# The last quarter of each FFN's down products by seven block products instead of eight

## What was changed

The plain rows and the second load of their weights are removed. The loop over quarters with seven products runs over all four. In the last quarter the product P = 2 moves behind P = 7, and `after_mm`, which queues work for the next stage, with it. The halo's statistic uses another PSUM bank, and the number of the weight tile from which the next stage's sums are made early is adapted.

```diff
@@ -34,7 +34,7 @@
     for p in range(NPAIR):
         out.append((tag + "g", p))
         out.append((tag + "u", p))
-    for n in list(range(9, 12)) + list(range(12)):
+    for n in range(12):
         out.append((tag + "d", n))
     return out
 
@@ -392,7 +392,7 @@
     nc = bass.Bass("TRN2", target_bir_lowering=False)
     x_d = nc.dram_tensor("xs", [2, 2, 128, 4096], F32, kind="ExternalInput").ap()
     xh_d = nc.dram_tensor("xh", [128, 1024], F32, kind="ExternalInput").ap()
-    wf_d = nc.dram_tensor("wf", [4 * NPAIR + 30, 128, 2048], F32, kind="ExternalInput").ap()
+    wf_d = nc.dram_tensor("wf", [4 * NPAIR + 24, 128, 2048], F32, kind="ExternalInput").ap()
     wm_d = nc.dram_tensor("wm", [NMIX, 128, 3072], F32, kind="ExternalInput").ap()
     gains_d = nc.dram_tensor("gains", [128, NGCOL], F32, kind="ExternalInput").ap()
     gattn_d = nc.dram_tensor("gattn", [128, 512], F32, kind="ExternalInput").ap()
@@ -760,7 +760,7 @@
                 sq_row(None, kc, "h")
 
         def halo_stat():
-            rh = norm_stats("h", 5)
+            rh = norm_stats("h", 1)
             for kc in range(8):
                 later(("h", "h"), lambda kc=kc: h_mul(None, kc, "h", G_MIX, rh))
 
@@ -976,7 +976,7 @@
             def dget(k):
 
                 while len(dn) < 3 * k + 3:
-                    dn.append(consume((tag + "d", ([9, 10, 11] + list(range(12)))[len(dn)])))
+                    dn.append(consume((tag + "d", len(dn))))
                 return dn[3 * k:3 * k + 3]
 
             def js(jg):
@@ -1001,38 +1001,16 @@
                 for lo, hi in ((0, 4), (4, 8), (8, 11)):
                     later(("T", P), lambda lo=lo, hi=hi: t_sum(o, a_, b_, lo, hi))
 
-            def plain_jg(k, t, jg, mid=None):
-                n = dget(k)[jg]
-                w = W[n % NSLOT]
-                for o in (3, 7):
-                    b = {3: 3, 7: 4}[o]
-
-                    def mm(e, o=o, b=b):
-                        for c, j in enumerate(js(jg)):
-                            for fh in range(2):
-                                inst = e.matmul(ps[b], lhsT=w[:, 2 * (o // 4) + fh, c * 128:(c + 1) * 128], rhs=A[:, j, 2 * fh + t, :],
-                                                start=(j == 0 and fh == 0), stop=(j == NPAIR - 1 and fh == 1))
-                        return inst
-                    S.op("pe", mm, reads=[w.k(2 * (o // 4) + fh, slice(0, NJ[jg] * 128)) for fh in range(2)]
-                         + [A.k(j, 2 * fh + t) for j in js(jg) for fh in range(2)], writes=[PB(b)])
-                    drain(3)
-                    if jg == 2:
-                        xadd(b, o, t)
-                        row(o, t, k > 0)
-                    if mid is not None and o == 3:
-                        mid()
-                tick()
-
             def dprod(dp, P, start, then=None):
                 b = 3 * (dp % 2) + {1: 0, 2: 0, 6: 1, 7: 1, 4: 1, 5: 2, 3: 2}[P]
                 wi, which = PROD[P]
-                ns_ = dget(1 + dp)
+                ns_ = dget(dp)
                 if P in (4, 5, 6, 7):
                     need(("T", P))
                 for jg in range(3):
                     n = ns_[jg]
                     if jg == 2:
-                        flush_pend(1 if (dp, P) == (2, 4) else 2)
+                        flush_pend(1 if (dp, P) == (3, 4) else 2)
                     if wi >= 4:
                         need(("w", n))
                     if wi == 2:
@@ -1078,7 +1056,7 @@
                     reads=[PB(b), xh.k(dp), xh.k(dp + 4)], writes=[xh.k(dp), xh.k(dp + 4)])
 
             def dsums(dp):
-                for n in range(base + 25 + 3 * dp, base + 28 + 3 * dp):
+                for n in range(base + 22 + 3 * dp, base + 25 + 3 * dp):
                     w_sums(n, not has_halo)
             jobs.extend(pre_jobs)
 
@@ -1088,58 +1066,48 @@
             t_sums(5)
             t_sums(6)
             dsums(0)
-            for jg in range(3):
-                plain_jg(0, 0, jg, (lambda: first_prod(0)) if jg == 2 and not has_halo else None)
-                if not has_halo:
-                    release(1)
-            if has_halo:
-                down_halo(0, 3, 5)
-                release(3)
             low_hook()
             t_sums(7)
             t_sums(4)
-            if has_halo:
-                first_prod(0)
-            for dp in range(3):
+            first_prod(0)
+            for dp in range(4):
                 b0 = 3 * (dp % 2)
                 if has_halo:
-                    down_halo(1 + dp, dp, 2 if dp == 1 else 5)
-                    for n in dget(1 + dp):
+                    down_halo(dp, dp, 2 if dp % 2 == 1 else 5)
+                    for n in dget(dp):
                         w_s3(n)
-                    if dp == 2:
+                    if dp == 3:
                         halo_sq()
-                dprod(dp, 2, False)
-                xadd(b0, dp, 1)
-                row(dp, 1)
+
+                def p2():
+                    dprod(dp, 2, False)
+                    xadd(b0, dp, 1)
+                    row(dp, 1)
+                if dp < 3:
+                    p2()
                 dprod(dp, 5, True)
                 xadd(b0 + 2, 4 + dp, 0)
-                if has_halo and dp == 2:
+                if has_halo and dp == 3:
                     halo_stat()
                 dprod(dp, 6, False)
                 xadd(b0 + 1, dp, 0)
-                if dp < 2:
+                if dp < 3:
                     dsums(dp + 1)
-                else:
-                    after_mm()
                 dprod(dp, 3, False)
                 xadd(b0 + 2, dp, 0)
                 row(dp, 0)
                 dprod(dp, 7, False)
                 xadd(b0 + 1, 4 + dp, 0)
                 row(4 + dp, 0)
-                if dp < 2:
+                if dp < 3:
                     first_prod(dp + 1)
                 else:
-                    plain_jg(4, 1, 0)
+                    after_mm()
+                    p2()
                 dprod(dp, 4, False)
                 xadd(b0 + 1, 4 + dp, 1)
                 row(4 + dp, 1)
                 release(3)
-            release(1)
-            for jg in range(1, 3):
-                plain_jg(4, 1, jg)
-                release(1)
-                flush_pend(2)
 
 
         def mixer(st, x, norm_t1, done0, done1):
@@ -1646,8 +1614,7 @@
                             if t == 1 and kc == 3:
                                 bg.append(h_sums()[0])
                     bg.extend(h_sums()[1:4])
-                    n = st_["consumed"] + 3
-                    later_sums.append(n)
+                    later_sums.append(st_["consumed"])
                 later_sums = []
                 fin_bg = []
 
```

## The program it belongs to

```python
def swiglu(h, w_gate, w_up, w_down):
    return (jax.nn.silu(h @ w_gate) * (h @ w_up)) @ w_down

def reference(x, ...):
    x = x + 0.5 * swiglu(rms_norm(x, ffn1_norm[l]), ffn1_w_gate[l], ffn1_w_up[l], ffn1_w_down[l])
    h = rms_norm(x, mix_norm[l])
    ...
    x = x + mixed @ w_out[l]
    x = x + 0.5 * swiglu(rms_norm(x, ffn2_norm[l]), ffn2_w_gate[l], ffn2_w_up[l], ffn2_w_down[l])
    return rms_norm(x, final_norm)
```

## The kernel as it stood

| | |
|---|---|
| time, median of 3 runs | 1190.84 us (1188.94 to 1191.68) |
| the profiled execution | 1188.67 us, span 1187.0 us on the slowest core |
| spans of the 8 cores | 1178.9 to 1187.0 us |
| granted TensorE clock, mean of each core | 0.987 to 0.993 |
| TensorE busy | 1110.0 us (94%), 5884 matmuls |
| VectorE busy | 749.0 us (63%), 1385 instructions |
| ScalarE busy | 478.7 us (40%) |
| chain that ended last | PE 83%, DMA 6%, DVE 4%, issue 3%, ACT 2% |

### Its profile

How to read it: one execution, slowest core, us unless ns; L and a number is a source line. 1 busy time by engine, 2 the same in 40 slices (tenths; PEclk the granted TensorE clock), 3 DMA queues, 4 the chain that set the end, 5 groups by cost and what they waited for, 6 DMA issues and landing times.

```text
span 1187.0 us, 18031 instructions; the slowest of 8 cores (1178.9 to 1187.0 us)
## 1 busy us (share of the span) xinstructions
PE 1110.0 (94%) x5884; PEld 513.5 (43%) x5884; DVE 749.0 (63%) x1385; ACT 478.7 (40%) x827; POOL 98.6 (8%) x182
## 2 busy tenths in 40 slices
PE   1499999899989999999999999999999999999994
PEld 0155555454444444444443344444444444444442
DVE  1446665745477785776678576583559687765834
ACT  3134444112355464444325444411255455444112
POOL 1000001002000000011001100110100001101100
PEclk9899999999999999999999999999999999999998
DMA  9325444725922139546539845475762036454554
GB/s 195 82 49 96 72 72 67 152 50 92 168 39 36 22 56 231 101 85 94 88 50 205 163 72 94 69 160 87 123 109 37 18 54 107 73 103 70 83 96 142
DMA packets 36859, 111.63 MB, mean 94 GB/s; under 512 B 3616, under 2 KB 13984, under 8 KB 36000
## 3 DMA queue, kind: packets, MB, share of 16 engines
q0 software_dynamic: 31584, 88.62, 45.5%
q1 hardware_dynamic: 4752, 20.78, 5.6%
q10 hardware_dynamic: 432, 1.07, 0.4%
HBM read 190.67 MB, written 8.39 MB: 168 GB/s over the span
## 4 chain that ended last, share of the span: by engine, by line
PE 83%; DMA 6%; DVE 4%; issue 3%; ACT 2%; SPq 0%; DVEq 0%; ACTq 0%; POOLq 0%; POOL 0%
PE psall L783 41%; PE psall L1050 16%; PE psall L1183 9%; PE psall L1013 4%; PE psall L1451 4%; DMA w_sb<-wf 3%; DMA identf_sb<-ident 3%; PE psall L795 2%; PE psall L748 2%; PE psall L906 2%; DVE x_sb L1558 1%; DMA w_sb<-wm 1%; DVE hq_sb L682 1%; PE psall L1333 1%; PE psall L1222 1%
## 5 line engine op out<-in xcount | busy, mean ns | idle before, releaser
L783 PE MATMUL psall<-hq_sb,w_sb 128*128 128x512 bf16 x1344 | 308.7, 379 | 2.5 <-ACT p_sb L711 1.3
L783 PE MATMUL psall<-ht_sb,w_sb 128*128 128x512 bf16 x1008 | 236.0, 381 | 11.9 <-DVE w_sb L579 9.7
L579 DVE TENSOR_TENSOR w_sb<-w_sb 128x512 bf16<-128x512 bf16 (+1 forms) x480 | 181.9, 414 | 72.8 <-DMA w_sb<-wf 47.5
L783 PEld LDWEIGHTS psall<-hq_sb,w_sb 128*128 128x128 bf16 x1344 | 129.9, 98 | 164.8 <-issue 14.2
L714 DVE TENSOR_TENSOR u_sb<-psall,u_sb 128x512 f32<-128x512 f32 x168 | 113.3, 686 | 96.1 <-ACT u_sb L711 91.5
L562 POOL DMA_DIRECT2D w_sb<-wf x148 | 82.8, 560 | 938.4 <-DVE u_sb L714 371.9
L783 PEld LDWEIGHTS psall<-ht_sb,w_sb 128*128 128x128 bf16 x1008 | 95.5, 98 | 137.7 <-issue 31.6
L741 ACT ACTIVATE sq_sb<-x_sb 128x512 bf16<-128x512 f32 x112 | 68.8, 627 | 205.9 <-DVE x_sb L917 139.7
L711 ACT ACTIVATE u_sb<-psall 128x512 f32<-128x512 f32 x168 | 99.7, 593 | 119.4 <-PE psall L783 103.7
L1183 PE MATMUL psall<-hq_sb,w_sb 128*128 128x512 bf16 x544 | 128.0, 381 | 5.4 <-DMA w_sb<-wm 2.0
L1050 PE MATMUL psall<-a_sb,w_sb 128*128 128x512 bf16 x528 | 125.1, 379 | 3.2 <-DVE x_sb L917 3.2
(11 more groups left out here) (94 smaller groups left out, 856.8 us busy)
## 6 DMA issues: line engine op xcount, KB each, us to landing
w_sb<-wf POOLq DMA_DIRECT2D x128, 512.0 KB, 7.7
w_sb<-wm POOLq DMA_DIRECT2D x16, 768.0 KB, 15.5
outT<-x_sb SPq DMA_DIRECT2D x16, 512.0 KB, 7.0
w_sb<-wf POOLq DMA_DIRECT2D x20, 384.0 KB, 8.8
x_sb<-xs SPq DMA_DIRECT2D x2, 2048.0 KB, 21.0
x_sb<-xs SPq DMA_DIRECT2D x6, 512.0 KB, 20.3
eb_sb<-biasT SPq DMA_DIRECT2D x2, 1024.0 KB, 6.6
mk_sb<-maskT SPq DMA_DIRECT2D x2, 1024.0 KB, 12.5
```

What stands on the lines that cost most here:

```text
L579: S.op("dve", lambda e: e.tensor_tensor(out=w[:, o, 0:c], in0=w[:, i0, 0:c], in1=w[:, i1, 0:c], op=op), reads=[w.k(i0, slice(0, c)), w.k(i ...
L783: inst = e.matmul(ps[b], lhsT=w[:, wi, c * 128:(c + 1) * 128], rhs=h_op(which, c)[0], start=(start and c == 0), stop=(c == 3), skip_group_ ...
```

## Measured

The edit saved 0.8% of the run time.

The changed kernel takes 1180.7 us (median of 6 runs, 1179.35 to 1183.44) beside 1190.72 us for the kernel before in the same comparison: ratio 0.992, 95% interval 0.9906 to 0.9935, which is 7.7 to 11.2 us less.

A forecast was written before the change was run, and what follows sets the result against it. The prediction took TensorE to set the time in the down products, with VectorE full as well in the first ones. Its sum was 1190.8 - 8.5 - 3 + 6 = 1185 us, with a range of 1177 to 1195 us.

The forecast's parts named there:

- 44 matmuls fewer: Down products: 352 plain matmuls (80.7 us) give way to 308 (73.5 us); 7 to 10 us saved, 8.5 taken, nearly all on the path.
- The wait in the first FFN: First FFN: second-quarter weights, issued only after plain rows and halo, take 14.84 us; now in slots free from the start, saving 3 us.
- 6 us lost at the starts of the other three FFNs: FFNs without the halo: plain rows no longer cover VectorE's activation differences; other raw products can move forward, so 2 us each.
- The ends: End of the FFN: plain rows covered the first half's norm (TensorE idles 2.1 of 12 us); earlier next-stage loads balance a loss.
- strongest way to the other side: VectorE cannot finish differences under raw products; each FFN loses 4 us at start, 2 at end: about 1200 us; slower 0.19.

## Looking back

### Why the prediction was right, and where its sum was not

The forecast was 1185 us with a range of 1177 to 1195, and faster; it came out at 1180.7 us. The direction and the range held, but the gain of 10 us was forecast as 5.8.

**The main cause: 44 matmuls fewer on the engine that sets the time there.** The sum gave 8.5 us for them, between 7 and 10. TensorE's busy time fell by 9.9 us, 1110.0 to 1100.1 us. With 44 matmuls put back into the changed kernel (11 in each FFN; the scheduler set its order anew), it took 1192.64 us, and no gain over the kernel before was left (ratio 1.003); 11 of them cost 2.2 to 2.7 us in three of the four FFNs. A run of 56 matmuls of the gates takes 12.09 us in the changed kernel's chain, 0.216 us each, or 9.5 us for 44:

```profile
100.42 12.09 PE psall L783 x56
```

The Trainium skill, page "TensorE: Matmul & The Clock Gate", section "Wait — 56ns, not 53.3ns?", gives 215.7 ns from start to start for 512 columns at full clock; an estimate by that figure is 9.5 us too, and the trace agrees.

That the whole came out at just this price is in part a balance. With the trace cut into stages (medians of the cores), these show, beyond the 2.4 us an FFN, 7.2 us of further gains and 7.3 us of losses; about 2 us of both is one wait for the norm, which on four of the eight cores stood behind the third FFN's last stretch before and is now counted with it.

**The wait in the first FFN: right, but half the size.** The sum took 3 us for a wait for the second quarter's weights, read from one core, where the idle time of the first FFN's down products was 5.3 us; the median of the cores was 3.7, and it fell to 2.2. These products gained 3.6 us, of which 2.4 are the matmuls. The forecast gave the late issue of these weights as the reason. It passed over that the mixer's bias and mask tables, 1 MB each, were issued 0.1 and 0.5 us ahead of the awaited tile, which took 14.84 us to land, where the median of its size (512 KB) was 7.7. No run parts the two reasons.

**The step that failed: 6 us lost at the starts of the other three FFNs**, because plain rows covered VectorE's differences of activations. The second FFN's down products gained 3.7 us, to 72.6 us with 0.0 us idle by the median of the cores, and the fourth's show no wait at their start. Two things cover the start, and with either one taken away little was lost. First, without the plain rows' tiles in the slots the first quarter's weights are there earlier, so that VectorE makes 5.2 us of its weight sums in the gaps ahead of the second FFN's down products, for 0.8 us before. Second, raw products of this quarter and the next, which need no sum and no difference, are pulled forward. With these sums held back and the mixer's tables loaded later, the kernel took 1181.7 us (1179.8 with the tables later alone); with the products of the first two quarters in program order, 1182.8. No run took both away and nothing else. With the removed tiles loaded again where they lay before the change, without plain rows, it took 1212.6 us; but the down products of the two FFNs that load the mixer's tables then grew by 11.3 and 9.6 us and those of the others by 2.2 and 6.7, so that part of this loss may be the tables'.

That the forecast erred by 4 us and not by 6 is in part luck: a loss that it did not name, the collision told next, took the place of some of what it charged for the starts.

**What was not foreseen: a collision of loads in the third FFN**, whose down products grew from 73.0 to 75.3 us. The call that issues the mixer's tables stood behind the plain rows. With these gone, the 2 MB start with the down products and share the DMA engines with the second quarter's weights, one of which took 14.63 us to land, where the median of its size (384 KB) is 6.9:

```profile
w_sb<-wf POOLq DMA_DIRECT2D x16, 384.0 KB, 6.9
```

TensorE waited 2.25 us on the slowest core, 0 to 2.7 us on the others. With the tables issued 16 us later no wait for weights was left and these products took 73.5 us on all cores, but other stages gave the gain back (1179.8 us). The Trainium skill, page "DMA: Bandwidth & Descriptors", section "Queues, rings and completion order", says that a DMA engine takes turns between its queues, packet by packet. The slower landing fits that; no run here shows the turns.

**The ends: balanced, as forecast, but not shown to be for its reason.** The last FFN's end idles 17.5 us for 14.9, which eats its 2.4 us. Against that the stretches of gates behind the second and third FFN are 2.4 and 2.3 us shorter. In each of them TensorE idles 1.7 us less; behind the third FFN this is the norm's wait, told above. The forecast's reason, earlier loads for the next stage, is there (the first of the mixer's weights behind the third FFN is issued at 819.3 us for 835.0 before), but what it brings was not tried.

Of the strongest way to the other side, 4 us lost at each start and 2 at each end, the starts did not show; the last FFN's end lost 2.6 us, and the third's idles 2.7 us for 2.0 to 2.3 before.

### What to carry to other kernels

Where an engine is busy in nearly every microsecond of a stage, as TensorE here, work removed from it can come out at its price, even if another engine gets more to do, as long as that engine's new work has gaps ahead of its deadline. Removing filler work also moves what stood behind it: see which loads are now issued earlier, and what they share the DMA engines with. What a removed load gives may be less its bytes than the slot in which the next tile now lies early; here both were put back together, so that this is argued and not shown.

### What was not expected of the hardware

A wait can cost more than its length. With 44 matmuls put back into the changed kernel, TensorE stood 4.78 us in the third FFN, waiting for a weight tile. The ten matmuls behind the wait took 4.42 us, where ten ahead of it took 2.32, about what 1.2 GHz gives for 2.4:

```profile
771.44 2.32 PE L1032 MATMUL psall<-T_sb,w_sb 128*128 128x512 bf16 x10
778.55 4.42 PE L1032 MATMUL psall<-a_sb,w_sb 128*128 128x512 bf16 x10 [4.78 <-DMA w_sb<-wf]
```

The granted clock was 0.72 and 0.80 in the two stretches of 7 us around it:

```profile
773.00:780.00 7.00, 2.22 (x8) 0.74 (x7) 5.17 (x8) 0.00 (x0) 0.00 (x0) 0.72 0.68 175
780.00:787.00 7.00, 7.00 (x27) 2.90 (x26) 3.45 (x7) 1.21 (x2) 0.00 (x0) 0.80 0.00 0
```

The length of the wait alone does not decide it. In the changed kernel the same wait was 2.25 us on core 7 and 2.68 us on core 4; the clock there stayed at 1.00, and the 14 matmuls behind it took 3.18 us. On cores 2 and 5 it was 2.26 and 2.74 us, and the same 14 took 4.87 us, with a granted clock of 0.72 and 0.74 from 774 to 780 us.
